# Layer kernel: sums of squares of q and k from two rounded parts, placed behind the next projection's first unit

## What was changed

- ScalarE: each `conv_out` of q and k gets one more step, a copy of `sq` rounded to fp32r into `sq_hi`, behind a drain; `squares` is counted after it. The gates' exponentials and their `Ln` move ahead of the four `Ln` of the sums.
- VectorE: behind `convolve(5)` two new subtractions of 128x1024 form `sq_lo = sq - sq_hi` in the place of `sq` (semaphore `squares_lo`). The gates' arithmetic moves ahead of the four multiplications by the l2 scale. `ones_r`, a matrix of ones in fp32r, is set once at the start of the program.
- TensorE: the sums become eight fp32r products of 128x512, two a bank, in the place of four float32 ones, and they stand behind `proj_T(0)` in place of ahead of it, waiting for `squares_lo`.
- `sq_hi` takes the place of `osb`, before that is written.

```diff
+        sq_lo = nc.alloc_sbuf_tensor_at("sq_lo", [P, 8, 256], F32R, offset=arena_base)
+        sq_hi = nc.alloc_sbuf_tensor_at("sq_hi", [P, 8, 256], F32R, offset=arena_base + 4 * 9264)
...
+        ones_r = sb("ones_r", [P, P], F32R)
...
                     if g < 2:
                         act.drain()
-                        fn(sq[:, 4 * g:4 * g + 4, :], cout[:, 4 * g:4 * g + 4, :], AF.Square).then_inc(sems["squares"], 1)
+                        fn(sq[:, 4 * g:4 * g + 4, :], cout[:, 4 * g:4 * g + 4, :], AF.Square)
+                        act.drain()
+                        fn(sq_hi[:, 4 * g:4 * g + 4, :], sq[:, 4 * g:4 * g + 4, :], AF.Copy).then_inc(sems["squares"], 1)
...
+                fn(st[:, 32:40], small[:, S_AL:S_AL + 8], AF.Exp)
+                act.wait_ge(sems["gate_in"], p.count("gate_in"))
+                fn(gat[:, :, 8:16], gat[:, :, 8:16], AF.Exp, scale=-1.0)
+                fn(gat[:, :, 16:24], gat[:, :, 16:24], AF.Exp, scale=-1.0)
+                act.drain()
+                fn(gat[:, :, 8:16], gat[:, :, 8:16], AF.Ln, bias=1.0).then_inc(sems["softplus"], 1)
...
+            dve.memset(ones_r[:, :].bitcast(F32), 1.0)
...
                 convolve(4)
                 convolve(5)
+                for g in range(2):
+                    k = slice(4 * g, 4 * g + 4)
+                    dve.wait_ge(sems["squares"], p.count("squares"))
+                    tt(sq_lo[:, k, :], sq[:, k, :], sq_hi[:, k, :].bitcast(F32), ALU.subtract).then_inc(sems["squares_lo"], 1)
                 dve.wait_ge(sems["softplus"], p.count("softplus"))
...
-                for j in range(4):
-                    if j % 2 == 0:
-                        pe.wait_ge(sems["squares"], p.count("squares"))
-                    acquire(2 + j, "act")
-                    pe.matmul(bank[2 + j][:, :], ones, arena[:, 512 * j:512 * (j + 1)], start=True, stop=True)\
-                        .then_inc(sems[f"act_bank{2 + j}"], 1)
+                def square_sums():
+                    for j in range(4):
+                        if j % 2 == 0:
+                            pe.wait_ge(sems["squares_lo"], p.count("squares_lo"))
+                        acquire(2 + j, "act")
+                        o, k = bank[2 + j].rearrange("p (a b) -> p a b", a=2), slice(2 * j, 2 * j + 2)
+                        pe.matmul(o, ones_r[:, :], sq_hi[:, k, :], start=True, stop=False)
+                        pe.matmul(o, ones_r[:, :], sq_lo[:, k, :], start=False, stop=True).then_inc(sems[f"act_bank{2 + j}"], 1)
...
                 proj_T(0, "rotated", uT)
+                square_sums()
                 proj_T(1, "rotated", uT)
```

More of the change, by code:

```diff
@@ L722, in _ @@
                     fn(o, o, AF.Exp, scale=-0.5).then_inc(sems["l2_scale"], 1)
[L723 to L728, removed]
                 def swap(j):
@@ L1464, in _ @@
                 dve.reciprocal(gat[:, :, 16:24], gat[:, :, 16:24])
+                for j in range(4):
+                    dve.wait_ge(sems["l2_scale"], p.count("l2_scale"))
+                    k = slice(2 * j, 2 * j + 2)
+                    stt(cout[:, k, :], cout[:, k, :], float(P) ** -0.5 if j < 2 else 1.0, sq[:, k, :], ALU.mult, ALU.mult)\
+                        .then_inc(sems["qk_unit"], 1)
                 rotate(0)
```

## What the kernel has to compute

```python
qkv = jax.nn.silu(centred_depthwise_conv(qkv, conv_w))
q, k, v = jnp.split(qkv, 3, axis=-1)
q, k, v = heads(q), heads(k), heads(v)          # 4 heads of 128
l2n = lambda t: t * lax.rsqrt(jnp.sum(t * t, axis=-1, keepdims=True) + NORM_EPS)
q = l2n(q) * GDN_HEAD_DIM ** -0.5
k = l2n(k)
...
g = -jnp.exp(a_log)[:, None, :, None] * jax.nn.softplus(a + dt_bias[:, None, :, None])
beta = jax.nn.sigmoid(bl)
```

## Where the time went without the edit

| | |
|---|---|
| times of 3 runs | 1928.51, 1936.93, 1928.29 us |
| median | 1928.51 us |
| profiled execution, span from first to last instruction | 1926.1 us |
| that span against the median | 2.4 us less |
| TensorE busy in the span | 1912.5 us (99%) |
| GpSimd busy | 1545.7 us (80%) |
| ScalarE busy | 1081.6 us (56%) |
| VectorE busy | 710.4 us (37%) |
| DMA, mean | 172 GB/s |

### One profiled run, no edit

The page is one execution under the profiler, slowest core; times in us unless marked ns, Lnnn a source line. Parts: engine busy times, 40 slices in busy tenths (PEclk is TensorE's granted clock), DMA queues, the critical chain, the costliest instruction groups (busy, mean ns, idle before and its releaser), DMA issues.

```text
span 1926.1 us, 28361 instructions
## 1 busy us (share of the span) xinstructions
PE 1912.5 (99%) x11293; PEld 1685.0 (87%) x11293; DVE 710.4 (37%) x1428; ACT 1081.6 (56%) x1439; POOL 1545.7 (80%) x1228
## 2 busy tenths in 40 slices
PE   9999999999999999999999999999999999999998
PEld 7888899988888888889999888888999998888887
DVE  2221767521311232128574231113577632122112
ACT  6645684456644575456735565446666667445443
POOL 6998786666899799979776759997767787888995
PEclk9999999999999999999999999999999999999999
DMA  8554543143555565555322535555443444445552
GB/s 321 179 204 175 197 154 132 45 177 130 219 197 183 187 227 205 179 193 186 143 88 105 187 125 207 188 196 202 152 160 145 148 160 153 175 177 206 196 182 103
DMA packets 48661, 331.50 MB, mean 172 GB/s; under 512 B 5393, under 2 KB 6289, under 8 KB 10514
## 3 DMA queue, kind: packets, MB, share of 16 engines
q1 hardware_dynamic: 44208, 314.61, 44.3%
q10 hardware_dynamic: 4322, 15.09, 2.3%
HBM read 328.63 MB, written 1.05 MB: 171 GB/s over the span
## 4 chain that ended last, share of the span: by engine, by line
PE 97%; ACT 1%; DVE 1%; issue 0%; ACTq 0%; DVEq 0%
PE bank L1966 20%; PE bank L1935 16%; PE bank L1936 16%; PE bank L1937 16%; PE bank L1970 10%; PE bank L2074 2%; PE bank L2098 2%; PE bank L2076 1%; PE bank L2412 1%; PE bank L2428 1%; PE bank L2040 1%; PE bank L2534 1%; PE bank L2513 1%; PE bank L2674 1%; PE bank L2088 0%; ACT arena L422 0%
## 5 line engine op out<-in xcount | busy, mean ns | idle before, releaser
L391 POOL TENSOR_TENSOR wlo<-raw,whi 128x512 fp32r<-128x512 f32 x1184 | 1501.0, 1305 | 332.5 <-ACT whi L422 331.9
L422 ACT ACTIVATE whi<-raw 128x2048 fp32r<-128x2048 f32 (+1 forms) x299 | 567.5, 1901 | 188.8 <-PE bank L1937 168.8
L422 ACT ACTIVATE arena<-bank 128x512 f32<-128x512 f32 (+4 forms) x389 | 210.3, 551 | 445.2 <-PE bank L1970 268.4
L1966 PE MATMUL bank<-uT,whi 128*128 128x512 f32 x1632 | 408.2, 392 | 0.0
L1966 PEld LDWEIGHTS bank<-uT,whi 128*128 128x128 f32 x1632 | 296.3, 189 | 55.0
L1970 PEld LDWEIGHTS bank<-uT,wlo 128*128 128x128 f32 x1632 | 222.6, 190 | 15.9
L1970 PE MATMUL bank<-uT,wlo 128*128 128x256 f32 x1632 | 227.6, 282 | 0.0
L1935 PE MATMUL bank<-uT,whi 128*128 128x256 f32 x768 | 222.5, 290 | 0.0
L1936 PE MATMUL bank<-uT,whi 128*128 128x256 f32 x768 | 217.1, 283 | 0.0
L1937 PE MATMUL bank<-uT,wlo 128*128 128x256 f32 x768 | 217.1, 283 | 0.0
L1935 PE MATMUL bank<-whi,uT 128*128 128x512 f32 (+1 forms) x416 | 160.8, 387 | 0.0
(11 more groups left out here) (321 smaller groups left out, 2702.0 us busy)
## 6 DMA issues: line engine op xcount, KB each, us to landing
raw<-in_w SPq DMA_DIRECT2D x295, 1024.0 KB, 4.8
rows<-in_rows ACTq DMA_DIRECT2D x22, 512.0 KB, 4.7
raw<-in_w SPq DMA_DIRECT2D x4, 512.0 KB, 6.7
arena<-in_mem ACTq DMA_DIRECT2D x2, 1024.0 KB, 7.8
x<-in_x SPq DMA_DIRECT2D x2, 512.0 KB, 5.2
arena<-in_amask ACTq DMA_DIRECT2D x1, 576.0 KB, 6.4
out<-x SPq DMA_DIRECT2D x1, 512.0 KB, 2.7
out<-arena SPq DMA_DIRECT2D x1, 512.0 KB, 2.7
```

What stands on the lines that cost most here:

```text
L391: r = pool.tensor_tensor(wlo[n % LAND][:, k], raw[n % LAND][:, k], whi[n % RING][:, k].bitcast(F32), ALU.subtract)
L422: return act.activation(o, i, f, **k)
L1966: pe.matmul(both, w[0][:, c], parts[:, :, k, :], start=start and k == 0, stop=False)
```

## Forecast, written ahead of the run

TensorE was taken to bound the kernel (97% of the span). 2 x (4.3 + 0.2) + 0.1 = 9.1 us slower, plus 2.6 for one clock fall, is 11.7: 1928.5 + 11.7 = 1940.2 us, range 1933 to 1947.

## Measured

Slower: a run takes 0.55% more time than it did.

| | before | changed |
|---|---|---|
| median of 6 runs each | 1928.4 us | 1937.39 us |
| lowest | 1926.36 us | 1936.73 us |
| profiled execution: its own time, span | –, 1926.1 us | 1937.71, 1935.9 us |
| mean granted clock of TensorE in the span | | 0.995 |
| ScalarE's table load ahead of the first SiLU of q | 248.63 us | 247.82 us |

The ratio is 1.0055, with a 95% interval of 1.0038 to 1.0073: the change makes the kernel about 9 to 10 us slower. The forecast was 1940.2 with a range of 1933 to 1947.

A forecast was written before the change was run, and what follows sets the result against it.

The forecast's parts named there:

- Removed, 4.53 us a layer: TensorE between m0+7 and m0+8: the stop for the float32 sums of squares goes, 9.05 us over both layers.
- ScalarE's copies, 2.26 us: One more drained step in each half, 2 x 1.13 us, delays the sixth centre taps and so VectorE's `convolve(5)`.
- Taking turns: VectorE's subtractions alternate with GpSimd's pieces, ending at 262.65 and 265.0; TensorE's stop is 8.8 us, 4.3 lost a layer.
- the lower bound of 2.3: Both VectorE subtractions without collision with GpSimd: 2.3 us, done at 263.2, 2.5 us lost a layer; as rival, chance 0.10.
- The collision rate of L1365, the upper bound: VectorE's subtractions slowed to 3.25 us each by GpSimd, done at 267.4, 6.7 us lost a layer; rival, chance 0.08.
- The products behind the wait: TensorE, after the second subtraction: four more fp32r products of 512 columns, 0.24 us apart, before m0+9.
- the 0.15 of waking up: TensorE: 0.15 us for waking up after its wait, added to the four products ahead of m0+9.
- `run_lo`, 0.2 a layer: ScalarE's chain through `swap(0)` to `run_lo`, where slack is small: 0.2 us lost a layer, bounds 0 and 0.4.
- The clock: TensorE's granted clock falls to half in the 5.3 us gap, in one layer or both: 2.6 us a fall, bounds 0 and 5.2.
- The sum: Whole kernel: 2 x (4.3 + 0.2) + 0.1 = 9.1 us slower at steady clock, 11.7 with one fall.
- Stop as forecast, clock stays: Rival, chance 0.30: TensorE's stop grows as worked out but its clock does not fall; +9.1 us, 1937.6.
- a wait hidden under m0+8: Rival, chance 0.05: subtractions done by 257.3, sums cost TensorE 2.0 us a layer, 5.1 us saved, 1923.4.

The follow-up runs named there:

- experiment 1: Changed kernel with VectorE's two subtractions ahead of `convolve(5)` instead of behind it: 1932.34 us, ratio 1.0025.
- Experiment 2: Changed kernel with ScalarE's rounding of unit m0+11 moved behind the gates' `Ln`, so GpSimd has no pieces during the subtractions: 1936.8 us, ratio 1.0043.
- experiment 4: Kernel before with its float32 sums moved behind m0+8 and the gates ahead of the `Ln`, no rounded parts: 1927.1 us, ratio 0.9996.
- experiment 6: Changed kernel without the low part: squares written to fp32r at once, summed by four products, no copy or subtraction: 1929.61 us, ratio 1.0011.
- experiment 8: Kernel of experiment 1 with a memset of 128x512 ahead of VectorE's first subtraction: 1932.66 us (one run).
- experiment 3: Changed kernel with 22 unread products of 512 columns in TensorE's first wait for `squares_lo`: 1937.73 us, ratio 1.005.
- experiment 9: Kernel of experiment 1 with ScalarE's copy to `run` ahead of `conv_out(2)`: 1931.57 us, ratio 1.0023.
- the second look at experiment 10: Rerun for its profile of the kernel of experiment 6 with the copy to `run` ahead of `conv_out(2)`: 1924.88 us, ratio 0.9988; first run 1924.1 us.

## Review

### Why the prediction was right

- **Removed, 4.53 us a layer.** Right: nothing stands between m0+7 and m0+8.
- **ScalarE's copies, 2.26 us.** Right: `convolve(5)` waited 6.38 us for the centre taps, where it waited 4.10, 2.28 more. No run takes this delay away by itself; it is read from the two rows. That the squares themselves had long been there was right as well: experiment 1 found them at 253.44, and it was the row of VectorE's program, not the arithmetic, that held TensorE.
- **Taking turns.** Right in the changed kernel. This execution ran 0.8 us ahead, so the forecast ends of the two subtractions are 262.65 - 0.8 = 261.85 and 265.0 - 0.8 = 264.2; the products that wait for them start at 261.86 and 264.08. Experiment 2 took the pieces away and the subtractions took 2.35, as the lower bound of 2.3 said. The collision rate of L1365, the upper bound, is out. The ground given for turns, that it is the same pair of engines, was too thin: in experiments 1, 4, 6 and 8 VectorE was held for three or four pieces of GpSimd in one go, so that they took turns here was in part luck.
- **The products behind the wait.** Mis-sized: four at 0.24 were put down, and they came 0.43 apart. These 0.76 us make up the 0.7 between the 4.3 forecast and the 5.0 found; they are the price of the clock, below, and not a second term. The second wait, forecast at 1.4 us, was 0.3 (263.74 to 264.08), because the four products ahead of it took 1.9 us at this clock. For the 0.15 of waking up the prediction names no row; the first product behind a wait cost 0.10 more than its neighbours at full clock (experiment 3) and 0.17 at half.
- **`run_lo`, 0.2 a layer.** Right: 5.16 from end to end, 4.96 of it the stop. `swap(0)` comes 4.5 us after m0+9 starts (4.4 forecast).
- **The clock.** The event was forecast, in both layers now, and its price was mis-sized: 2.6 us a fall, the middle between 0 and 5.2, against 0.7 to 0.8 measured (experiment 3, and the distances of the four products). The step that went wrong is the one that priced a fall as if the whole slow stretch were full of products. The row at the program's start has TensorE busy all through; in the changed kernel the slow stretch of 6.8 us (259.2 to 266.0) holds 3.0 us of waits and 1.9 us of products that hide beside the second subtraction, where the clock costs nothing. What counted were the products behind the last wait: four of 512 columns, 4 x 0.19 = 0.76 us. The 0.19 could have been had from the earlier trace rows beforehand. That the slow stretch would end just as m0+9 starts could not: in experiment 9 it reached 3.4 us into m0+9 and took 1.4 us there besides.
- **The sum.** With the measured terms, 5.16 + 5.36 + 0.1 gives 10.6 us, nearly the sum with a steady clock (9.1) plus 0.8 a layer. The forecast of 11.7 had one fall of 2.6 where there were two of 0.8: 1.1 us too much. In the spans it was 1.9 high, and the other 0.8 is the shorter start of this execution. The medians lie 9.0 apart, so there it was 2.7 high.
- **The nearest number belongs to a rival.** *Stop as forecast, clock stays* said 1937.6, and 1937.39 was measured. The rows of the clock rule it out: the clock fell in both layers. That the time still came out at its number is chance, two falls at 0.8 against the 0.8 of the start and the share of the two groups of times. The time alone could not have told the two cases apart.

Not foreseen was what lies behind the stop. I wrote that a wait hidden under m0+8 would save 2 x 2.5 us. Experiments 4 and 6 made the sums free of TensorE's waits and the stretch to `run_lo` gained 0.2 us a layer, because only 0.26 us of slack separate `run_lo` from its reader. I had used that number to price a delay and not to cap a gain. That rival was wrong by its size.

### What to carry to other kernels

A new step that consumes a result inherits the place at which it is put in its engine's program, so price the wait for the work ahead of it there, not for its operands. Before promising what an earlier result is worth, read the next consumer's slack as well: here 0.26 us capped a gain of 2.5. With the copy to `run` ahead of a SiLU and its table load, the reader after that, of VectorE's decays, capped it again, at 1.05 us from one `run_lo` to the next. A clock that falls inside a wait costs only what the products in its slow remainder lose (0.8 us here, 1.5 where that remainder was full of products of 256 columns); count those products.

### What the runs showed of the hardware that was not expected

- An operation of VectorE with two inputs in SBUF can be held until GpSimd's whole row of pieces ends: 6.1 us in experiment 1, 5.6 in experiment 8, 3.3 for 16 columns in experiments 4 and 6. In the changed kernel, and before it, the same pair took turns piece by piece. The Trainium skill ("SBUF — State Buffer", Who interferes with whom) has the second to come blocked until the first one's instruction ends; the rows of the changed kernel agree, those of experiments 1, 4, 6 and 8 do not, as several more pieces went first (four in experiment 1: 258.44 - 253.44 is 5.0 us of pieces of 1.25). What decides between the two was not found. A memset is not held (0.48 us).
- TensorE's granted clock fell inside a wait of 5.2 us, and also with waits of 2.0 and 0.7 us around four products (experiment 9) and behind one of 3.3 us (experiment 6). With waits of 0.9 and 1.06 us it did not (the second look at experiment 10). The lengths alone do not decide it: in layer two, waits of 2.0 and 1.05 us around four products came with a fall in experiment 9 and without one in experiment 1. At the end of the span before the change the fall came 5 us after the last product; here it came less than 3 us after it. I had taken the one row for the rule, and it was not.
